# A two-group mixer layer on eight cores: input rows normalised, scaled and shifted with positions on partitions, and rows and keys transposed by DMA

**Profiler page.** How to read it: one execution, slowest core, us unless ns; L and a number is a source line. 1 busy time by engine, 2 the same in 40 slices (tenths; PEclk the granted TensorE clock), 3 DMA queues, 4 the chain that set the end, 5 groups by cost and what they waited for, 6 DMA issues and landing times.

```text
span 1485.3 us, 23013 instructions; the slowest of 8 cores (1470.2 to 1485.3 us)
## 1 busy us (share of the span) xinstructions
PE 1278.8 (86%) x7662; PEld 640.3 (43%) x7662; DVE 906.1 (61%) x1129; ACT 876.4 (59%) x1495; POOL 702.7 (47%) x534
## 2 busy tenths in 40 slices
PE   0688777999999699999999699999999699999661
PEld 0444233454545245454544244454545244544420
DVE  0444375575757757666667666666667575757454
ACT  0456463767667276767676366766675466756642
POOL 0234241646464445555564455555554445555443
PEclk9999898999999899999999799999999899999676
DMA  6874735313131441212131613121223613030072
GB/s 217 288 246 147 230 114 180 114 58 114 58 114 65 112 158 71 100 62 109 58 121 70 207 52 120 52 106 66 98 81 114 212 57 115 1 124 5 29 241 76
DMA packets 55048, 169.37 MB, mean 114 GB/s; under 512 B 6956, under 2 KB 11948, under 8 KB 53912
## 3 DMA queue, kind: packets, MB, share of 16 engines
q1 hardware_dynamic: 51956, 167.37, 32.4%
q10 hardware_dynamic: 2980, 0.53, 0.2%
HBM read 132.49 MB, written 35.40 MB: 113 GB/s over the span
## 4 chain that ended last, share of the span: by engine, by line
PE 47%; DVE 15%; issue 13%; ACT 8%; DMA 7%; POOL 7%; ACTq 2%; SPq 1%; DVEq 0%; POOLq 0%
PE bank L253 42%; PE bank L297 4%; POOL Sp L1370 4%; DVE WOG L1068 2%; DVE E L1138 2%; ACT XN L660 2%; DVE STMP L1105 2%; DVE SPb L1124 2%; DMA XN<-xp 1%; DVE MIXB L1156 1%; DVE SG L1113 1%; DMA X<-w_in 1%; DVE KT L1155 1%; ACTq L594 1%; ACT SBF L775 1%
## 5 line engine op out<-in xcount | busy, mean ns | idle before, releaser
L253 PE MATMUL bank<-HT,Win 128*128 128x512 bf16 (+1 forms) x2720 | 615.7, 375 | 34.4 <-ACT Q L689 16.2
L253 PEld LDWEIGHTS bank<-HT,Win 128*128 128x128 bf16 x2720 | 245.2, 100 | 309.5 <-issue 55.9
L253 PE MATMUL bank<-Win,HT 128*128 128x512 bf16 (+1 forms) x1040 | 241.7, 387 | 8.0 <-POOL Win L1404 3.1
L1370 POOL TENSOR_TENSOR Sp<-STMP,DEC 128x512 f32<-128x512 f32 x128 | 140.7, 1099 | 212.7 <-DVE STMP L1105 109.7
L1362 POOL TENSOR_TENSOR X<-X,SHF 128x1024 f32<-128x1024 f32 x64 | 196.7, 3098 | 40.6 <-DVE X L1078 40.6
L1105 DVE TENSOR_TENSOR STMP<-bank,Sp 128x512 f32<-128x512 f32 x128 | 88.3, 690 | 177.5 <-POOL Sp L1370 125.7
L253 PEld LDWEIGHTS bank<-Win,HT 128*128 128x128 bf16 (+1 forms) x1040 | 101.9, 100 | 125.3 <-issue 17.0
L1380 POOL TENSOR_TENSOR MIXA<-SG,SPb 128x512 bf16<-128x512 f32 (+1 forms) x68 | 90.0, 1324 | 131.3 <-DVE SPb L1124 129.9
L1389 POOL TENSOR_TENSOR KI<-TH,EI 128x512 bf16<-128x512 f32 (+1 forms) x68 | 89.8, 1321 | 125.2 <-ACT EI L746 124.3
L253 PE MATMUL bank<-WOG,MIXA 128*128 128x512 bf16 x512 | 129.5, 393 | 22.4 <-DVE WOG L1068 16.5
L1078 DVE SCALAR_TENSOR_TENSOR X<-X,RST,GF 128x1024 f32<-128x1024 f32 x64 | 124.7, 2002 | 21.4 <-POOL RST L1354 15.7
(11 more groups left out here) (147 smaller groups left out, 1779.9 us busy)
## 6 DMA issues: line engine op xcount, KB each, us to landing
XN<-xp SPq DMA_DIRECT2D x64, 512.0 KB, 5.8
X<-xp SPq DMA_DIRECT2D x64, 512.0 KB, 5.8
yp<-X SPq DMA_DIRECT2D x64, 512.0 KB, 3.0
XN<-w_out SPq DMA_DIRECT2D x24, 512.0 KB, 5.2
X<-w_ada SPq DMA_DIRECT2D x8, 1024.0 KB, 6.7
X<-w_adaf SPq DMA_DIRECT2D x8, 1024.0 KB, 6.4
X<-w_in SPq DMA_DIRECT2D x6, 1024.0 KB, 15.0
WOG<-w_in SPq DMA_DIRECT2D x5, 1024.0 KB, 15.2
```

Source lines behind the costliest of these rows:

```text
L253: return nc.tensor.matmul(out, lhsT, rhs, start=start, stop=True, skip_group_check=True)
L1370: nc.gpsimd.tensor_tensor(state(p, n), STMP[:], DEC[:, n, :].unsqueeze(2).broadcast_to([128, 4, 128]), ALU.mult)._wait_ge(s_stmp.sem, s_st ...
```

**Old kernel.**

| | before |
|---|---|
| time, median of 3 runs (range) | 1485.27 us (1482.5 to 1485.54) |
| time of the profiled execution | 1486.9 us |
| span of its slowest core | 1485.3 us (the cores: 1470.2 to 1485.3) |
| TensorE busy | 1278.8 us, 86% |
| VectorE busy | 906.1 us, 61% |
| ScalarE busy | 876.4 us, 59% |
| GpSimd busy | 702.7 us, 47% |
| chain that ended last | TensorE 47%, VectorE 15%, issue 13%, ScalarE 8%, DMA 7%, GpSimd 7% |

**Computes.**

```python
mod = silu(c) @ w_ada + b_ada
shift, scale, gate = split(mod, 3)
h = rmsnorm(x, norm_g) * (1 + scale) + shift          # per sequence
u, v, ga, qb, fb, ib, gb = split(h @ w_in)            # 7 sections of 512 columns
v = layernorm(v); sp = Wm @ v + b_sp                  # over 128 positions, 4 channel groups
a_out = u * sp * silu(ga)
fg = lb + (1 - lb) * sigmoid(fb); k = 1 - fg; log_f = log(fg)
q_dec = silu(qb) * exp(cumsum(log_f)); k_inv = k * exp(-cumsum(log_f))
att = causal(q_dec @ k_inv.T)                         # within a block
dS = k_end.T @ ib;  S = decay * S + dS                # from block to block
o = rmsnorm(att @ ib + q_dec @ S_start)
x = x + gate * (concat(a_out, o * silu(gb)) @ w_out)
y = rmsnorm(x, g_final) * (1 + scale_f) + shift_f
```

**Change tried.** The rows keep positions on partitions: VectorE multiplies each row tile (128x1024) by the reciprocal norm and by a broadcast row of scale (`GB`), then adds a broadcast row of shift (`SHB`) and writes bf16. SyncE issues a DMA transpose of each such tile into `HT`. `KT` is filled by one DMA transpose of the whole of `KI`. TensorE's transposes, their evictions and ScalarE's part of the normalisation go. TensorE's state updates move from the gb and ga chunks to the f and q chunks, its attention products from q to gb; the other engines' lists follow. The scale and shift rows are computed as rows, written to HBM and read back as broadcasts. `XN` becomes `XU` (three row tiles and their bf16 forms), `SPb` shares the memory of `KI`, and w_out of a new sequence is loaded in the iteration that uses it. The small constants come in three packed loads instead of 17 small ones.

```diff
...
-    XN = sb("XN", [128, 4, D])
+    XU = sb("XU", [128, 6, 512])
+    GB, SHB = sb("GB", [128, D]), sb("SHB", [128, D])
...
-    SPb = sb("SPb", [128, 2, 512])
...
+    SPb = flat(KI[:]).bitcast(F32).rearrange("p (j c) -> p j c", j=2)
...
+    def xu(g, t):
+
+        if g == 0 and t == 3:
+            return SG[:, 0:2, :]
+        return XU[:, 1:4:2, :] if t == 3 else XU[:, 2 * t:2 * t + 2, :]
+
+    def hx(t):
+
+        return XU[:, 1 if t == 3 else 2 * t, :].bitcast(BF16)
...
-    def pe_tr(pe, g, k):
-        if not live(g):
-            return
-        c = GR[g]
-        if k == 0:
-            pe.wait_ge(s_xnd.sem, s_xnd.done(g))
-            pe.wait_ge(s_xna.sem, s_xna.done(g))
-        if c.smp:
-            fr = (s_htd, s_htd.at(g, k + 1)) if k % 2 == 0 else (s_hta, s_hta.at(g, k))
-        else:
-            fr = (s_htd, s_htd.at(g, k // 2)) if k % 2 == 0 else (s_hta, s_hta.at(g, k // 2))
-        b = take(pe, ("ht", g, k), *fr)
-        for t in range(c.NT):
-            i = nc.tensor.transpose(b[:, t * c.TS:(t + 1) * c.TS], XN[:c.TS, t, k * 128:(k + 1) * 128], IDF[:c.TS, :c.TS])
-        i.then_inc(s_tr.sem, 1)
...
     def pe_v(pe, g, t):
         if live(g):
-            if t == 0:
-                pe.wait_ge(s_htd.sem, s_htd.done(g))
-                pe.wait_ge(s_hta.sem, s_hta.done(g))
+            if t < GR[g].NT:
+                pe.wait_ge(d_ht[t].sem, d_ht[t].done(g))
...
-    def pe_kt(pe, p, h):
-        if not live(p):
-            return
-        c = GR[p]
-        b = take(pe, ("kt", p, h), s_kte, s_kte.at(p, h))
-        pe.wait_ge(s_ki.sem, s_ki.at(p, h))
-        bv = b[:].bitcast(BF16)
-        for t in range(c.NT):
-            i = nc.tensor.transpose(bv[:c.TS, t * 128:(t + 1) * 128], KI[:, h, t * c.TS:(t + 1) * c.TS], IDB[:, :])
-        i.then_inc(s_kt.sem, 1)
...
             pe_fm(pe, g, "f", h, OF, s_f, (s_th, s_th.at(g, h)))
-        for h in range(4):
-            pe_kt(pe, p, h)
+            if h:
+                pe_ds(pe, p, h - 1)
         for h in range(4):
             pe_fm(pe, g, "q", h, OQ, s_q, (s_qs, s_qs.at(g, h)))
-            pe_att(pe, p, h)
+            pe_ds(pe, p, 3 + h)
             pe_modf(pe, it, h)
         for h in range(4):
             pe_fm(pe, g, "gb", h, OGB, s_gb, (s_sgb, s_sgb.at(g, h)))
-            pe_ds(pe, p, h)
+            if h == 0:
+                pe_ds(pe, p, 7)
+            pe_att(pe, p, h)
             pe_modf(pe, it, 4 + h)
         for h in range(4):
             pe_fm(pe, g, "ga", h, OGA, s_ga, (s_sg, s_sg.at(g, h)))
-            pe_ds(pe, p, 4 + h)
             pe_modf(pe, it, 8 + h)
...
-        for k in range(4):
-            pe_tr(pe, g + 1, k)
-        pe_out(pe, p, 0, "b")
-        pe_tr(pe, g + 1, 4)
-        pe_tr(pe, g + 1, 5)
-        pe_out(pe, p, 1, "b")
-        pe_tr(pe, g + 1, 6)
-        pe_tr(pe, g + 1, 7)
-        pe_out(pe, p, 2, "b")
-        pe_out(pe, p, 3, "b")
+        for i in range(4):
+            pe_out(pe, p, i, "b")
...
+        act.wait_ge(s_gsh.sem, 3)
+        act.dma_start(out=modscr[:, 3, :].rearrange("b (j c) -> b j c", j=2), in_=GR6).then_inc(d_scr.sem, 16)
+        act.wait_ge(s_gsh.sem, 5)
+        act.dma_start(out=modscr[:, 4, :].rearrange("b (j c) -> b j c", j=2), in_=SHR).then_inc(d_scr.sem, 16)
+        act.wait_ge(d_scr.sem, 32)
+        act.dma_start(out=GB[:], in_=modscr[0:1, 3, :].partition_broadcast(128)).then_inc(d_gb.sem, 16)
+        act.dma_start(out=SHB[:], in_=modscr[0:1, 4, :].partition_broadcast(128)).then_inc(d_gb.sem, 16)
...
-    def act_xn(act, g, t):
-        if not live(g) or GR[g].smp:
-            return
-        nc.scalar.activation(XN[:, t, :], XN[:, t, :], AF.Copy, scale=RSTD[:, t:t + 1])._wait_ge(s_rstd.sem, s_rstd.done(g)).then_inc(s_xna.sem, 1)
-
-    def act_ht(act, g, k):
-        if not live(g):
-            return
-        c = GR[g]
-        if g == 0 and k == 1:
-            act.wait_ge(s_gsh.sem, 3)
-        if g > 0 and k == 1:
-            act.wait_ge(s_i.sem, s_i.done(g - 1))
-        b = bank_of["ht", g, k]
-        for c0, c1, r in c.segs:
-            nc.scalar.activation(HT[:, k, c0:c1], b[:, c0:c1], AF.Identity, bias=SH[:, k, r:r + 1], scale=G[:, k, r:r + 1])._wait_ge(
-                s_tr.sem, s_tr.at(g, k)).then_inc(s_hta.sem, 1)
...
-    def act_kt(act, p, h):
-        if not live(p):
-            return
-        c = GR[p]
-        if p > 0:
-            act.wait_ge(s_mixb.sem, s_mixb.done(p - 1))
-        bv = bank_of["kt", p, h][:].bitcast(BF16)
-        nc.scalar.activation(KT[:c.TS, h, 0:c.NT * 128], bv[:c.TS, 0:c.NT * 128], AF.Copy)._wait_ge(s_kt.sem, s_kt.at(p, h)).then_inc(s_kte.sem, 1)
...
+        late = it % 4 == 1 and it > 1
+        if not late:
+            act_sq(act, g + 1, 0)
+            act_sq(act, g + 1, 1)
         act_f(act, g, 0)
         act_vh(act, g)
+        if not late:
+            act_sq(act, g + 1, 2)
         for h in (1, 2, 3):
             act_f(act, g, h)
-        for h in range(4):
-            act_kt(act, p, h)
+            act_sbf(act, p, h - 1)
         act_cast_f(act, it, 1)
         for h in range(4):
             act_q(act, g, h)
-            act_sq(act, g + 1, h)
+            act_sbf(act, p, 3 + h)
             if h == 1:
                 act_cast_f(act, it, 3)
         act_cast_f(act, it, 5)
-        for h in range(4):
-            act_gb(act, g, h)
-            act_sbf(act, p, h)
-            if h == 1:
-                act_cast_f(act, it, 7)
+        act_gb(act, g, 0)
+        act_sbf(act, p, 7)
+        act_gb(act, g, 1)
+        act_cast_f(act, it, 7)
+        act_gb(act, g, 2)
+        if not late:
+            act_sq(act, g + 1, 3)
+        act_gb(act, g, 3)
         act_cast_f(act, it, 9)
-        for h in range(4):
-            act_ga(act, g, h)
-            act_sbf(act, p, 4 + h)
-            if h == 1:
-                act_xn(act, g + 1, 1)
-                act_cast_f(act, it, 11)
-            if h == 2:
-                act_xn(act, g + 1, 3)
+        if late:
+            act_sq(act, g + 1, 0)
+            act_sq(act, g + 1, 1)
+        act_ga(act, g, 0)
+        act_ga(act, g, 1)
+        if late:
+            act_sq(act, g + 1, 2)
+        act_cast_f(act, it, 11)
+        act_ga(act, g, 2)
+        act_ga(act, g, 3)
+        if late:
+            act_sq(act, g + 1, 3)
...
+        for c in (2, 3):
+            r = GR6[:, c % 2, :]
+            nc.vector.tensor_tensor(r, bank_of["mod", c][0:6, 0:512], r, ALU.add)._wait_ge(s_mod.sem, 8).then_inc(s_gsh.sem, 1)
+        nc.vector.scalar_tensor_tensor(GR6, GR6, 1.0, NGR, ALU.add, ALU.mult)._wait_ge(s_gsh.sem, 2).then_inc(s_gsh.sem, 1)
+        for c in (0, 1):
+            r = SHR[:, c % 2, :]
+            nc.vector.tensor_tensor(r, bank_of["mod", c][0:6, 0:512], r, ALU.add)._wait_ge(s_mod.sem, 8).then_inc(s_gsh.sem, 1)
...
-    def dve_xn(dve, g, t):
+    def dve_xm(dve, g, t):
+
         if not live(g) or t >= GR[g].NT:
             return
         TS = GR[g].TS
-        nc.vector.tensor_scalar(XN[:TS, t, :], XN[:TS, t, :], RSTD[:TS, t:t + 1], None, ALU.mult)._wait_ge(s_rstd.sem, s_rstd.done(g)).then_inc(s_xnd.sem, 1)
-
-    def dve_ht(dve, g, k):
-        if not live(g):
-            return
-        if g > 0 and k == 0:
-            dve.wait_ge(s_i.sem, s_i.done(g - 1))
-        elif k == 0:
-            dve.wait_ge(s_gsh.sem, 3)
-        b = bank_of["ht", g, k]
-        for c0, c1, r in GR[g].segs:
-            nc.vector.tensor_scalar(HT[:, k, c0:c1], b[:, c0:c1], G[:, k, r:r + 1], SH[:, k, r:r + 1], ALU.mult, ALU.add)._wait_ge(
-                s_tr.sem, s_tr.at(g, k)).then_inc(s_htd.sem, 1)
+        if t == 0 and GR[g].smp:
+            dve.wait_ge(d_gb.sem, 32 * NSEQ + 64)
+        elif t == 0:
+            dve.wait_ge(d_gb.sem, 32 * (g // 4 + 1))
+        v = xu(g, t)[:TS]
+        nc.vector.scalar_tensor_tensor(v, v, RSTD[:TS, t:t + 1], two(GB[:TS, :]), ALU.mult, ALU.mult)._wait_ge(
+            s_rstd.sem, s_rstd.at(g, t // 3)).then_inc(s_xm.sem, 1)
+
+    def dve_h(dve, g, t):
+
+        if not live(g) or t >= GR[g].NT:
+            return
+        TS = GR[g].TS
+        nc.vector.tensor_tensor(two(hx(t)[:TS]), xu(g, t)[:TS], two(SHB[:TS, :]), ALU.add)._wait_ge(s_xm.sem, s_xm.at(g, t)).then_inc(s_h.sem, 1)
...
-        dve_wout(dve, sq, 0)
-        dve_wout(dve, sq, 1)
-        dve_wout(dve, sq, 2)
-        dve_fin(dve, q, 0)
-        dve_fin(dve, q, 1)
-        dve_wout(dve, sq, 3)
-        dve_wout(dve, sq, 4)
-        dve_wout(dve, sq, 5)
-        dve_fin(dve, q, 2)
-        dve_fin(dve, q, 3)
-        dve_wout(dve, sq, 6)
-        dve_wout(dve, sq, 7)
-        dve_cast_f(dve, it, 0)
-        dve_att(dve, p, 0)
-        dve_att(dve, p, 1)
-        dve_cast_f(dve, it, 2)
-        dve_att(dve, p, 2)
-        dve_att(dve, p, 3)
-        dve_cast_f(dve, it, 4)
-        dve_cast_w(dve, it, 3)
-        dve_modr(dve, it, 0)
-        dve_stmp(dve, p, 0)
-        dve_stmp(dve, p, 1)
-        dve_cast_f(dve, it, 6)
-        dve_xn(dve, g + 1, 0)
```

(252 more changed lines are left out.)

261 lines of the change are left out of this document (117 added, 144 removed).

**Effect.** The kernel now needs 6.3% more time.

| | before | after |
|---|---|---|
| time | 1485.4 us (median of 4) | 1578.2 us (1577.36 and 1579.05) |
| ratio after/before | | 1.0627, 95% interval 1.0596 to 1.0657 |
| profiled execution, span of its slowest core | 1486.9, 1485.3 us | 1577.36, 1575.8 us |
| TensorE busy | 1278.8 us, 86% | 1260.8 us, 80% |
| VectorE busy | 906.1 us, 61% | 971.2 us, 62% |

What follows compares the result with a forecast made beforehand. TensorE was taken to set the pace in a steady iteration of 76.0 us; eleven steady iterations give 43 us. Sum: 1485 - 43 - 12 - 5 + 1 = 1426 us, range 1396 to 1464 us.

Steps and rivals of the forecast that it cites:

- VectorE fits: Steady iteration: at most 16 us of added passes bring VectorE to 66.7 of 71.6 us; 0.5 us taken off for waits.
- What TensorE saves: Steady iteration: 32 row transposes at 1.75 us for 16 and 16 key transposes at 0.89 us, together 4.4 us less.
- The slower case that was named: DMA transposes of four row tiles, 5.8 us each in sequence: 5 us more in 15 iterations, 1560 us; chance of slower 0.10.
- Iterations that begin a sequence: Three iterations where TensorE waited 26.3 us for attention masks: earlier state updates, later w_out load, 12 us gained together.
- The start: Start of the kernel: loses the chain of small loads, gains a round trip through HBM; 5 us gained.
- the tail: End of the kernel: the change costs 1 us there.

**Why the prediction was wrong.**

The prediction was 1426 us (1396 to 1464), from 4.4 us of transposes taken off TensorE in each of the steady iterations; the kernel took 1578.2 us, 6.3% more than before.

**Main cause.** The change put eight full passes over 128x1024 fp32 per iteration on VectorE (scale and shift of four row tiles, 1.28 and 1.22 us each alone), into the part of the iteration where GpSimd does its own passes over the same memory (eight state steps of 1.04 us, the shift passes of the final norm at 2.3 us each). Such passes of the two engines do not run side by side: one waits for the other. In a steady iteration six of the eight state steps took 1.95 or 2.01 us; before, seven had taken 1.04 us and one 1.48 us. With the waits in VectorE's list added, the first half of the iteration (from the scale of v's norm to VectorE's first multiplication of u) grew from 32.3 to 41.6 us, TensorE waited 7.2 us of an iteration for banks that VectorE empties, and the iteration went from 76.0 to 81.7 us, although its other half had become 3.7 us shorter. The proof is a pair of runs with VectorE's list the same, instruction for instruction: with the waits on the reciprocal norm ordered away a steady iteration took 78.1 us, and with GpSimd's shift pass cut to one column besides it took 71.0 us (1539.8 and 1444.7 us in all). The first half became 6.0 us shorter by the cut; 5.8 us of them are three passes of VectorE that had stood beside shift passes. The eight row passes and five slowed state steps were still there and fitted: it is their sum with the shift passes and the waits that is too long for the half.

A part of the loss is TensorE's clock. In the changed kernel TensorE sat idle until 812.4 us, and from 813 to 816 us the granted clock was 0.50, the lower of its two levels (1.2 GHz). Its busy time in a steady iteration was 74.0 us; with the shift pass cut the granted clock was 1.00, and its list, which is the same, took 70.4 us. Of the 10.7 us between 71.0 and 81.7 us, 7.1 us are TensorE idle and 3.6 us TensorE busy for longer.

The Trainium skill, "SBUF — State Buffer", section "SBUF: two separate sides", states that VectorE and GpSimd have a pair of memory ports in common, held for a whole instruction by whichever starts first; of VectorE's instructions it names those in a two-port mode, and those with two operands in that memory when GpSimd's instruction reads it too. The traces agree: the scale pass, with two such operands, took 3.36 us beside a shift pass and 1.28 us without it, while the state update, which has one of its operands in PSUM, took 0.69 us at the median in both kernels. The row multiplication of the kernel before, with one tensor operand in that memory, took 0.75 us at the median, and 2.8 us beside a shift pass where the state updates were moved alone; no trace shows whether it ran in such a mode.

**The step that failed: "VectorE fits".** The prediction added 16 us of passes to 50.7 us busy, found 66.7 us below the new 71.6 us of an iteration, and took off 0.5 us for waits. The busy time was even too high: it was 54.4 us after. The 2.0 us taken for a pass held time spent waiting for GpSimd (alone it is 1.28 us), and what VectorE gives up was not taken off. But an average over the iteration says nothing about the half in which the work has to be done, or about the idle time that an in-order list has to carry: 27 of 81.7 us after, 10.0 us of it in two waits on the reciprocal norm. Ordering these two away gave 3.6 us per iteration; leaving one of the two passes per row tile out gave as much; both together 6 to 8 us, and 1475.3 us in all.

**What TensorE saves: right.** With the shift pass cut, TensorE's busy time in a steady iteration is 70.4 us, 4.4 us less than the 74.8 us of before, and the iteration takes 71.0 us; the prediction's 76.0 - 4.4 is 71.6. In the changed kernel itself it was 74.0 us, at a mean granted clock of 0.96: 3.6 of the 4.4 us were lost again.

**The slower case that was named: the DMA transposes. Wrong case.** The prediction feared 5.8 us for each transposed row tile, one after the other. The median from issue to landing was 3.3 us, four were issued within 5.4 us in a steady iteration, and TensorE waited for them 3.7 us in the whole run.

**Iterations that begin a sequence: right way, wrong size.** 12 us were expected for the three, 28.6 us came: 96.0, 97.1 and 95.6 us became 86.7, 86.6 and 86.8 us. VectorE's state updates now stand between its w_out products, not behind all of them, and the transposes are gone here too; which of the two gave how much was not tried.

**The start: wrong sign.** The prediction expected to gain 5 us, from fewer small loads and in spite of a round trip of the scale and shift rows through HBM; 26.5 us were lost up to the end of the second iteration. The row passes of the first groups stand before VectorE's conversions of w_in, for which TensorE waited 32.3 us, and the scale and shift rows make their round trip through HBM first. This is read from the trace and was not tried. In the timeline after, the conversion waits for the row passes and TensorE 18.53 us for the conversion:

```profile
58.50 1.28 DVE L982 SCALAR_TENSOR_TENSOR XU<-XU,RSTD,GB 128x1024 f32<-128x1024 f32 x1 [6.39 <-DMA SHB<-modscr]
...
68.32 1.22 DVE L946 CAST Win<-SBF 128x2048 bf16<-128x2048 f32 x1
...
70.17 9.46 PE L270 MATMUL bank<-Win,HT 128*128 128x512 bf16 x31 [18.53 <-DVE Win L946]
```

**Two smaller losses that the prediction left out or put at 1 us, read from the trace and not tried.** In iterations 3, 7 and 11, which prepare the first rows of a new sequence, the loads of its scale and shift rows are issued ahead of the row loads; ScalarE's squares come 9.9 us late, and as they stand before its evictions of f and v, TensorE waits for a bank, as the timeline after shows:

```profile
371.60 1.06 ACT L608 ACTIVATE JUNK<-XU 128x1024 bf16<-128x1024 f32 x1 [9.89 <-DMA XU<-xp]
...
376.76 0.58 PE L270 MATMUL bank<-IB,KT 64*128 64x128 bf16 x4 [4.45 <-ACT VH L666]
```

These iterations took 88.3, 85.9 and 85.4 us, 2 to 6 us more than their neighbours. In the tail the key transposes of the sample group are queued behind six w_out loads of 512 KB, and TensorE waited 17.7 us for them; the tail became 14.1 us longer, not 1 us.

What stays open is whether moving the state updates into the f and q chunks costs anything by itself while the shift passes run. Put back, with the row passes spread otherwise, the kernel took 1539.1 us; moved alone in the kernel before, 1540.6 us; both runs also moved passes of VectorE and GpSimd against each other. With the shift pass cut, the state updates were in f and q and TensorE was idle for 0.6 of 71.0 us, so there the place costs at most that.

**What to carry to other kernels.**

When TensorE sets the pace and work is moved from it to VectorE, compare the work with the length of the stretch in which it must be done, not with the iteration. Count GpSimd's passes over the same memory into that stretch as if they ran on VectorE; VectorE's state updates, with one operand in PSUM, were not slowed here. Look through the new list of an in-order engine for instructions that need a value from two engines away, and see what stands behind them. A pass whose mean is far above its minimum in the trace may already wait for the other engine: the final norm's pass had a mean of 2.0 us and a minimum of 1.27 us before the change, and beside GpSimd's shift passes it took 3.4 us.

**What the runs showed of the hardware.**

A DMA transpose of a 128x1024 bf16 tile from SBUF to SBUF cost SyncE 1.28 us to issue at the median and landed 3.3 us after at the median (2.6 to 7.9 us); one of 128x2048 landed after 4.3 us. Almost nothing of GpSimd's and VectorE's passes over the same memory overlaps: two shift passes of GpSimd and two row passes of VectorE, begun together, took 6.7 us (799.24 to 805.96 us in the run with the waits ordered away), where the pairs alone take 4.7 and 2.5 us, 7.2 us in sum.
